# Two more raw weight buffers and half the scratch for dynamic DMAs in a two-block transformer kernel

## The diff under test

The number of raw buffers NRAW goes from 6 to 8, 8 KB more per partition; the ring of low parts has the same addresses and grows with it, as does the set of semaphores for landed chunks. The room comes from the scratch that the program keeps for dynamic DMAs, which is set to 8192 bytes, and the first tile starts 8192 bytes lower. The tiles ahead of the raw ring thus lie 8 KB lower, and those behind it keep their addresses. LOOK, the four high buffers, the plan of chunks and all arithmetic stay.

```diff
@@ -13,7 +13,7 @@
 SC = 128.0 ** -0.5
 BIG = 3.0e38
 EPS = 1e-6
-NRAW, NHI, LOOK = 6, 4, 3
+NRAW, NHI, LOOK = 8, 4, 3
 FF2 = 5632
@@ -216,7 +216,7 @@
     def __init__(self, nc, a):
         self.a = a
         self.s = Signals(nc)
-        base, top = [16512], nc.sbuf_usable_end
+        base, top = [8320], nc.sbuf_usable_end
 
         def region(n):
             at = base[0]
@@ -2860,7 +2860,7 @@
     from concourse import bacc
     from concourse.bass_utils import run_bass_kernel_spmd
 
-    nc = bacc.Bacc("TRN2", target_bir_lowering=False, num_devices=1)
+    nc = bacc.Bacc("TRN2", target_bir_lowering=False, num_devices=1, dynamic_dma_scratch_size=8192)
```

## What the kernel has to compute

```python
# first block
h = rms_norm(x, norm_mix[l])
z = h @ w_in[l]
...                       # spatial gating, dilated attention, compressed attention
x = x + jnp.concatenate([out_a, out_b, out_c], axis=-1) @ w_out[l]
h = rms_norm(x, norm_xattn[l])
m = rms_norm(mem, norm_mem[l])
q = (h @ xattn_wq[l]).reshape(bsz, S, X_HEADS, HEAD_DIM)
kv = (m @ xattn_wkv[l]).reshape(bsz, n_mem, 2, X_HEADS, HEAD_DIM)
...
x = x + o @ xattn_wo[l]
h = rms_norm(x, norm_mlp[l])
x = x + jnp.square(jax.nn.relu(h @ w_up[l])) @ w_down[l]
...
# second block, with modulation from c and c_ctx
sh_m, sc_m, gt_m, sh_f, sc_f, gt_f = [m[:, None, :] for m in
    jnp.split(jax.nn.silu(c) @ w_mod[l] + b_mod[l], N_MOD, axis=-1)]
...
p_lat = h_lat @ w_in[l]
p_ctx = h_ctx @ w_in[l]
...                       # gated linear scan and windowed attention
x = x + gt_m * (jnp.concatenate([hg_lat, at_lat], axis=-1) @ w_out[l])
x = x + gt_f * swiglu(modulate(rms_norm_2(x, norm_ffn_g[l]), sh_f, sc_f),
                      w_gate_up[l], w_down[l])
```

## Baseline

| | us |
|---|---|
| median of 3 runs | 2674.6 |
| lowest, highest | 2669.98, 2674.74 |
| span of the profiled execution | 2671.4 |
| PE busy | 2628.5 (98%) |
| DVE busy | 1790.4 (67%) |
| ACT busy | 1281.2 (48%) |
| POOL busy | 30.4 (1%) |
| hardware queue of the weights, share of 16 engines | 66.5% |
| mean granted TensorE clock | 0.997 |

### Its profile

The page is one execution under the profiler, slowest core; times in us unless marked ns, Lnnn a source line. Parts: engine busy times, 40 slices in busy tenths (PEclk is TensorE's granted clock), DMA queues, the critical chain, the costliest instruction groups (busy, mean ns, idle before and its releaser), DMA issues.

```text
span 2671.4 us, 34219 instructions
## 1 busy us (share of the span) xinstructions
PE 2628.5 (98%) x13536; PEld 2200.2 (82%) x13536; DVE 1790.4 (67%) x2476; ACT 1281.2 (48%) x1774; POOL 30.4 (1%) x58
## 2 busy tenths in 40 slices
PE   8899999999999999999999999999999999999999
PEld 7798889788888888778878788888788888888887
DVE  5667665576788888866766775577666666454555
ACT  5434564555534435355655455655444444434433
POOL 1000000000000000000000000000000000000000
PEclk9999999999999999999999999999999999999999
DMA  8786655578778777876777754544567777666665
GB/s 265 245 270 197 198 166 178 154 246 262 254 260 261 252 260 260 277 237 190 231 220 235 230 181 133 163 146 133 158 210 251 249 252 226 178 195 190 188 194 177
DMA packets 301872, 572.51 MB, mean 214 GB/s; under 512 B 20156, under 2 KB 28640, under 8 KB 301584
## 3 DMA queue, kind: packets, MB, share of 16 engines
q1 hardware_dynamic: 297744, 558.11, 66.5%
q0 software_dynamic: 3792, 12.14, 1.7%
q10 hardware_dynamic: 176, 0.07, 0.0%
HBM read 568.15 MB, written 2.10 MB: 213 GB/s over the span
## 4 chain that ended last, share of the span: by engine, by line
PE 86%; DVE 5%; DMA 4%; ACT 3%; issue 2%; SPq 0%; DVEq 0%; ACTq 0%
PE ps L1775 24%; PE ps L1777 24%; PE ps L1776 24%; PE ps L1769 2%; PE ps L1770 2%; PE ps L1771 2%; DMA raw<-in_w_in 2%; PE ps L1717 2%; DVE wlo L2403 1%; ACT whi L2085 1%; DMA raw<-in_w_down 1%; DVE acc L2421 1%; DMA raw<-in_w_mod 1%; PE ps L1871 1%; ACT Eb L2172 0%
## 5 line engine op out<-in xcount | busy, mean ns | idle before, releaser
L2403 DVE TENSOR_TENSOR wlo<-raw,whi 128x1024 fp32r<-128x1024 f32 x857 | 1043.3, 1223 | 689.3 <-ACT whi L2085 680.3
L2085 ACT ACTIVATE whi<-raw 128x1024 fp32r<-128x1024 f32 x857 | 903.6, 1059 | 1028.4 <-PE ps L1777 281.3
L1775 PE MATMUL ps<-whi,th 128*128 128x512 f32 (+1 forms) x3128 | 1239.7, 396 | 12.8 <-DVE wlo L2403 10.8
L1777 PE MATMUL ps<-whi,tl 128*128 128x512 f32 (+1 forms) x3128 | 1214.5, 388 | 0.0
L1776 PE MATMUL ps<-wlo,th 128*128 128x512 f32 (+1 forms) x3128 | 1213.2, 388 | 0.0
L1775 PEld LDWEIGHTS ps<-whi,th 128*128 128x128 f32 x3128 | 588.8, 188 | 142.0 <-DVE wlo L2403 18.3
L1777 PEld LDWEIGHTS ps<-whi,tl 128*128 128x128 f32 x3128 | 588.3, 188 | 123.4
L1776 PEld LDWEIGHTS ps<-wlo,th 128*128 128x128 f32 x3128 | 589.4, 188 | 115.2 <-issue 1.4
L2421 DVE SCALAR_TENSOR_TENSOR acc<-raw,silc,acc 128x512 f32<-128x512 f32 x480 | 344.6, 749 | 27.8 <-DMA raw<-in_w_mod 22.8
L1769 PE MATMUL ps<-th,whi 128*128 128x256 f32 (+1 forms) x656 | 191.0, 291 | 0.7 <-DVE wlo L2403 0.5
L1770 PE MATMUL ps<-th,wlo 128*128 128x256 f32 (+1 forms) x656 | 186.4, 284 | 0.0
(11 more groups left out here) (318 smaller groups left out, 1296.1 us busy)
## 6 DMA issues: line engine op xcount, KB each, us to landing
raw<-in_w_in SPq DMA_DIRECT2D x240, 512.0 KB, 4.2
raw<-in_w_down SPq DMA_DIRECT2D x216, 512.0 KB, 4.7
raw<-in_w_mod SPq DMA_DIRECT2D x192, 512.0 KB, 3.9
raw<-in_w_gate_up SPq DMA_DIRECT2D x176, 512.0 KB, 3.7
raw<-in_w_up SPq DMA_DIRECT2D x128, 512.0 KB, 4.0
raw<-in_w_out SPq DMA_DIRECT2D x64, 512.0 KB, 4.0
raw<-in_xattn_wkv SPq DMA_DIRECT2D x16, 512.0 KB, 3.7
raw<-in_xattn_wq SPq DMA_DIRECT2D x8, 512.0 KB, 3.6
```

Source lines behind the costliest of these rows:

```text
L1775: pe.matmul(p, xh, wh[:, c, c0:n], start=a and (form == "rows" or tb == 0), stop=False, skip_group_check=True)
L1777: ins = pe.matmul(p, xl, wh[:, c, c0:n], start=False, stop=z, skip_group_check=True)
L2085: self.e.activation(t.his[g % NHI][:, 0:n], t.raws[j % NRAW][:, 0:n], ACT.Copy).then_inc(*s.hi.up(g))
L2403: self.e.tensor_tensor(t.los[j % NRAW][:, 0:n], t.raws[j % NRAW][:, 0:n], t.his[g % NHI][:, 0:n].bitcast(F), ALU.subtract).then_inc(*s.lo. ...
```

## Forecast, written ahead of the run

TensorE's projection products were taken to bound the kernel, busy 2628.5 of 2671.4 us. Of about 11 + 9 = 20 us reachable, 8 us were taken off, scratch 0, giving 2666.5 us, range 2655 to 2676 us in 8 of 10.

## Timing with the edit

The kernel now needs 1.0% less time.

The changed kernel takes 2647.7 us in the median (2644.9 to 2649.5, 4 runs) against 2674.7 us for the kernel before, a ratio of 0.9899 with a 95% interval of 0.9887 to 0.9910. It is faster by 27 us, 1.0%. The forecast had 2666.5 us, with 2655 us as its lowest.

The account below looks back on a forecast made before the run.

Parts of the forecast that it names:

- Direction and bottleneck: Whole kernel: TensorE's products bound it, PE busy 98% of the span; no work removed, transfers start two chunks earlier.
- The scratch: Halved scratch for the software queue, which moves 12.14 of 572.5 MB and loads far ahead of use: 0 us.
- the reachable sum: At TensorE: about 11 us of waits for low parts plus 9 us of longer first products, about 20 us.
- the share taken of it: A bit under half of the reachable 20 us was forecast as gain: 8 us off.
- TensorE's waits for a late low part: Before L1775, 10.8 us in 13 waits, and before L1769, 0.5 us: waits that deeper buffers could reach.
- Waits for results of epilogues: Waits in the first 130 us were put partly to epilogues, which deeper buffers don't mend; no gain counted.
- The first products: L1775 took 25.2 us more than L1777 of the same count; 8 to 10 us of it estimated as late splits.
- 725 to 1150 us: Stretch where ScalarE waited 151.0 and 92.7 us for w_down and w_up transfers, most of it hidden behind queued products.
- the first 130 us: Waits there belong partly to epilogues and a busy DMA system, which deeper buffers don't mend.
- The way to the other side: Four transfers in flight and earlier modulation adds delay splits or a small load: 2684 us; slower by over 0.2%: 0.11.

## Looking back

### Why the prediction was wrong

**The cause of the gain.** The kernel is 27 us faster because each weight transfer is issued two chunks earlier. (A chunk of projection weights, once it has landed, is split by ScalarE and then VectorE into a high and a low part, and TensorE multiplies both.) With the earlier transfers alone, and all engines in their old order, the time was 2642.8 us, ratio 0.9875; with the smaller scratch and the lower addresses alone it was unchanged, ratio 1.0006; with the new order of the engines but transfers as late as before it was slower, ratio 1.0085; and with seven buffers in place of eight it lay between, ratio 0.9933.

**Direction and bottleneck: right.** The prediction said that TensorE's products bound the kernel, that no work is removed, and that the change acts on the path from transfer to split to product. TensorE's busy share went from 98% to 99%, and the time that splits waited for transfers fell from 725 us to 108 us in total over all weight tensors.

**The scratch: right.** The halved scratch was given 0 us, and with the lower addresses and no deeper ring the kernel measured within 0.2% of no change.

**The step that failed: the reachable sum and the share taken of it.** The prediction counted TensorE's waits for a late low part, 11.3 us, and about 9 us by which late splits lengthen the first of the three products of a tile; it took 8 of these 20. Waits for results of epilogues (the work on a projection's results: rotation, softmax, gates, sums) it left to the epilogues, at nothing. The 23.7 us between the two profiled executions are made up otherwise:

- Waits for low parts fell by 9.8 us, from 11.3 to 1.5. This term was there, and nearly all of it came, where less than half had been taken.
- The rest of TensorE's idle time, put at nothing, fell by 7.6 us (of 17.4 in all, from 42.9 to 25.5, less 9.8). Waits for a rotation, a softmax, a gate and a modulation sum, 8.2 us before, are gone, and a few smaller ones changed both ways.
- The first products did not shorten by much: their excess over the third products (L1775 over L1777) was 25.2 us before and is 24.1 after, about 1 us where 9 had been counted. TensorE's busy time as a whole fell by 6.3 us, from 2628.5 to 2622.2. About 1 us of that can be its clock (last section); no run takes the rest apart.

With the transfers alone TensorE's whole idle time fell by 20.0 us, to 22.9.

**Why waits for epilogues count.** ScalarE and VectorE each take up their splits and their epilogue work in the order of the program. When a split stands waiting for its transfer, the epilogue behind it waits too, though its inputs are there. A stretch before the change shows this. First ScalarE, then VectorE, then TensorE, in order of time (start, duration, instruction, idle before it):

```profile
1513.59 1.09 ACT L2361 ACTIVATE rt<-ps 128x512 f32<-128x512 f32 x2
1514.54 0.30 ACT L2102 ACTIVATE acc<-ps 128x128 f32<-128x128 f32 x1
1517.54 1.06 ACT L2085 ACTIVATE whi<-raw 128x1024 fp32r<-128x1024 f32 x1 [2.70 <-DMA raw<-in_w_in]
...
1515.43 0.75 DVE L2421 SCALAR_TENSOR_TENSOR acc<-raw,silc,acc 128x512 f32<-128x512 f32 x1
1518.63 1.23 DVE L2403 TENSOR_TENSOR wlo<-raw,whi 128x1024 fp32r<-128x1024 f32 x1 [2.45 <-ACT whi L2085]
1519.78 1.27 DVE L2779 TENSOR_REDUCE sm<-rt 128x4 f32<-128x512 f32 x2
...
1533.14 0.66 PE L1717 MATMUL ps<-ident,stg 128*128 128x128 f32 x4 [2.30 <-DVE stg L2814]
```

The squares in rt were ready at 1514.68, and VectorE took them up at 1519.78, 5.1 us later: for 2.45 us of these it stood idle at a split whose high part was late, since ScalarE had waited 2.70 us for the transfer. Some 13 us on, TensorE waited 2.30 us for the end of the same chain. The same stretch after the change:

```profile
1495.65 1.09 ACT L2361 ACTIVATE rt<-ps 128x512 f32<-128x512 f32 x2
...
1496.95 1.05 ACT L2085 ACTIVATE whi<-raw 128x1024 fp32r<-128x1024 f32 x1
...
1498.04 1.22 DVE L2403 TENSOR_TENSOR wlo<-raw,whi 128x1024 fp32r<-128x1024 f32 x1 [0.80 <-ACT whi L2085]
1499.18 1.27 DVE L2779 TENSOR_REDUCE sm<-rt 128x4 f32<-128x512 f32 x2
...
1513.27 0.60 PE L1717 MATMUL ps<-ident,stg 128*128 128x128 f32 x4
```

Now rt is ready at 1496.74 and taken up at 1499.18, 2.4 us later, and TensorE doesn't wait at that turn at all. The Trainium skill says in "PSUM — Partial Sum Buffer", section "Engine vs sequencer instructions", that the queues of ScalarE and VectorE are strict FIFO; this trace agrees, with the 2.45 us above in which VectorE stood idle and the squares were ready. How much of the 7.6 us comes about in this way is read from this stretch and from the experiment with the transfers alone, not measured wait by wait.

**Where the gain was looked for: a third of it was there.** The prediction rested on 725 to 1150 us, where ScalarE had waited 243.7 us for w_down and w_up. Followed product by product through both traces, the changed kernel gained 7.7 of its 23.7 us in that stretch, and 5.7 of these in its last 90 us, where TensorE had waited for low parts (before, 1060 to 1150 us):

```profile
PE ps L1775 <- DVE wlo L2403: 4.3, 4, 1.4
```

The length of ScalarE's waits did not tell the place. From 350 to 1060 us it had waited 280 us for transfers, TensorE had been fed all the same, and the changed kernel gained only 2.0 us there:

```profile
ACT whi L2085 <- DMA raw<-in_w_up: 171.7, 99, 4.4
ACT whi L2085 <- DMA raw<-in_w_down: 108.5, 61, 4.4
```

The prediction wrote off the first 130 us as bound by epilogues and a busy DMA system; 4.0 us came there, and 2.5 up to 350 us. Another 9.1 us came in 1150 to 1580 us, where modulation adds, epilogues and projections are mixed.

**A collision that depth rides over.** Between 1129 and 1132 us before the change GpSimd starts its loads of context, final norm and masks. The last line here is the weight transfer that follows them on the chain of work:

```profile
ctxx<-in_ctx POOLq DMA_DIRECT2D x2, 512.0 KB, 7.2
gt<-in_final_norm POOLq DMA_DIRECT2D x1, 1024.0 KB, 10.8
hgm<-in_consts POOLq DMA_DIRECT2D x1, 384.0 KB, 11.7
...
1131.54 10.79 DMA raw<-in_w_mod
```

The weight transfer took 10.8 us, where the median of its kind over the whole kernel is 3.9. The Trainium skill, "DMA: Bandwidth & Descriptors", section "Issuing engines are not separate DMA queues", states that transfers of all issuing engines run on the same 16 DMA engines and interleave, and these rows agree with it, 10.8 against 3.9 us. From 1130 to 1150 us TensorE waited 3.3 us for low parts before the change. The changed kernel's lead over the kernel before, product by product, grows by 4.0 us between 1125 and 1150 us, and by 1.4 in the 25 us before; with seven buffers the lead shrank there, from 6.2 to 4.1 us. That the collision makes this step is read from the rows; a kernel without these loads wasn't run.

**The way to the other side.** The prediction named modulation adds that VectorE meets earlier as the danger. That was a real cost, 26 us, when the transfers were not earlier. In the changed kernel, in which they are, it is some 5 us at most: the transfers alone, without the new order, took 2642.8 us against its 2647.7, but the intervals of the two ratios (0.9856 to 0.9894 and 0.9887 to 0.9910) overlap, so this difference isn't settled. The traces put it before 350 us: there the kernel with the transfers alone was 13.3 us ahead of the kernel before, and the changed kernel 6.5 us.

### What to carry to other kernels

When the engines that prepare operands also run epilogues in one queue, price a late transfer by everything that stands behind it, not only by the product that needs it. The total wait of such an engine for transfers says little: 280 us of it were worth 2.0 us where TensorE had products in stock (350 to 1060 us), while 5.9 us came in the 65 us from 1515 on, where an epilogue chain and low parts made TensorE wait and its clock fell. More buffers act in two ways, earlier transfers and, in a kernel like this one, whose plan lets each engine go on as far as buffers are free, another order of the work; test them apart. Here the first alone gave 30 us, and the second alone cost 26; together they gave 27, so the two don't add, and the order costs little once the transfers are early.

### What the hardware showed beyond what was expected

Part of the differences is TensorE's clock, most of all where the order was changed alone. The mean granted clock was 0.997 before, 0.998 after, 0.999 with the transfers alone and 0.992 with the order alone. Four rows of the stretch from 200 to 350 us, of the kernel before, of the order alone, of the transfers alone and of the changed kernel (busy time of PE, PEld, DVE, ACT, POOL, then the granted clock, DMA share, GB/s):

```profile
200.00:350.00 150.00, 144.71 (x914) 127.27 (x914) 104.05 (x259) 74.40 (x165) 2.13 (x3) 0.99 0.61 193
```

```profile
200.00:350.00 150.00, 133.20 (x838) 118.05 (x838) 91.88 (x221) 60.48 (x135) 2.13 (x3) 0.92 0.54 173
```

```profile
200.00:350.00 150.00, 150.00 (x933) 131.78 (x932) 103.59 (x258) 74.71 (x168) 2.13 (x3) 1.00 0.63 198
```

```profile
200.00:350.00 150.00, 147.14 (x907) 129.36 (x907) 102.27 (x257) 73.99 (x166) 2.13 (x3) 0.98 0.60 191
```

The clock has two levels, 1.2 and 2.4 GHz. It was never at the lower one in this stretch when TensorE was busy all 150 us, and it was there for part of the time in the kernel that left TensorE idle for 16.8 us. The two don't go strictly together: the changed kernel left it idle for 2.9 us here, less than the kernel before, and had 0.98. One stretch at the lower level in the kernel before starts about a microsecond after the end of TensorE's 2.30 us wait at 1533 us (columns as above):

```profile
1534.00:1538.00 4.00, 3.72 (x9) 3.00 (x10) 4.00 (x5) 1.38 (x2) 0.00 (x0) 0.57 0.35 130
```

So a wait can cost more than its own length. By the traces' records of the granted clock, it stood at the lower level for 45.0 us with the order alone, 14.0 us before the change, 12.2 after it and 3.4 with the transfers alone. TensorE's busy time for the same 13536 products goes the same way: 2640.5, 2628.5, 2622.2 and 2618.8 us. As an estimate from these, half the time at the lower level is the most that is given up: 22.5, 7.0, 6.1 and 1.7 us. The clock can thus have about 1 us of the 23.7 gained between the profiled executions, some 5 us of the 29.7 with the transfers alone, and up to 15.5 of the 28.1 lost with the order alone.
